# Asking for two weight slabs three steps later in the chunk stage of a hybrid decoder layer

## What was changed

In GpSimd's program the request for au1 moves from step n = 3 to n = 6, and the one for av0 from n = 6 to n = 9. What each request waits for, and the slot that it fills, stay the same. The request for av1 stays behind step 10.

```diff
@@ -1470,9 +1470,9 @@
                 if 3 <= n and 2 * (n - 3) + 3 < 16:
                     load_value(2 * (n - 3) + 2)
                     load_value(2 * (n - 3) + 3)
-                if n == 3:
+                if n == 6:
                     load("au1")
-                if n == 6:
+                if n == 9:
                     load("av0")
             load("av1")
             pool.wait_ge(S["o_mm"], at("o_mm", 7))
```

## The program it belongs to

```python
h = rmsnorm(x, norm_w)
proj = h @ w_in
a_u, a_v, a_g, b_q, b_k, b_v, b_r, b_g, x_q, x_g = jnp.split(proj, split_points(), axis=-1)
a_vn = rmsnorm(a_v, a_vnorm_w)
a_o = spatial_gating(a_u, a_vn, a_ws, a_bs)
log_a = jax.nn.log_sigmoid(b_r @ b_wa + b_ba) / GATE_TAU
o_b, s_new = gla(b_q, b_k, b_v, log_a, s0)
o_b = rmsnorm(o_b, b_onorm_w)
o_x = memory_attention(x_q, mk, mv)
branches = jnp.concatenate([a_o * silu(a_g), o_b * silu(b_g), o_x * silu(x_g)], axis=-1)
y = x + branches @ w_out
```

## Where the time went without the edit

| of the span, slowest core | |
|---|---|
| TensorE matmuls busy | 707.6 us (91%) |
| VectorE, ScalarE, GpSimd busy | 292.3, 220.3, 218.6 us |
| chain of waits that ended last, by engine | TensorE 61%, DMA 18%, ScalarE 5%, VectorE 5%, issue 5%, GpSimd 4% |
| of it, waits for the key tiles (ck) | 4% |
| of it, waits for the value tiles (cv) | 1% |
| a W slab from w_in, issue to landing | 17.4 us, median of 14 |
| a wo slab, issue to landing | 30.5 us, median of 4 |

### Its profile

How to read it: one execution, slowest core, us unless ns; L and a number is a source line. 1 busy time by engine, 2 the same in 40 slices (tenths; PEclk the granted TensorE clock), 3 DMA queues, 4 the chain that set the end, 5 groups by cost and what they waited for, 6 DMA issues and landing times.

```text
span 777.4 us, 12489 instructions; the slowest of 8 cores (755.8 to 777.4 us)
## 1 busy us (share of the span) xinstructions
PE 707.6 (91%) x4545; PEld 410.0 (53%) x4545; DVE 292.3 (38%) x513; ACT 220.3 (28%) x453; POOL 218.6 (28%) x290
## 2 busy tenths in 40 slices
PE   5878969999999999899989969889899999999995
PEld 2434446456766568565656645556565554444442
DVE  0554636674100201433342332423433354423334
ACT  3151544352112312211112333208741121112122
POOL 7241254212000301754653653314222110000001
PEclk9879999999999999999999999999999999999999
DMA  9854180795350397998768294939906902433422
GB/s 214 162 183 156 38 279 10 94 179 83 84 78 1 50 190 113 178 169 175 156 148 145 47 167 70 177 56 121 178 2 186 199 2 75 175 149 129 196 109 109
DMA packets 65518, 97.78 MB, mean 126 GB/s; under 512 B 4641, under 2 KB 51250, under 8 KB 60722
## 3 DMA queue, kind: packets, MB, share of 16 engines
q0 software_dynamic: 52080, 44.11, 40.6%
q1 hardware_dynamic: 13378, 52.87, 20.0%
HBM read 125.18 MB, written 15.89 MB: 181 GB/s over the span
## 4 chain that ended last, share of the span: by engine, by line
PE 61%; DMA 18%; ACT 5%; DVE 5%; issue 5%; POOL 4%; SPq 1%; DVEq 0%; ACTq 0%; POOLq 0%
PE P L321 19%; PE P L707 16%; PE P L327 12%; DMA ss<-S0f 9%; DMA ck<-ckT 4%; PE P L431 3%; DMA wss_f<-wsTs 2%; PE T L344 2%; PE P L334 2%; PE P L355 1%; DMA bias_s<-biasS 1%; POOL Sb L1407 1%; PE P L456 1%; PE P L690 1%; DMA cv<-cv 1%
## 5 line engine op out<-in xcount | busy, mean ns | idle before, releaser
L321 PE MATMUL P<-hT,W 128*128 128x384 bf16 x1536 | 265.5, 331 | 3.0 <-ACT branchT L777 3.0
L321 PEld LDWEIGHTS P<-hT,W 128*128 128x128 bf16 x1536 | 151.3, 100 | 100.8 <-issue 10.4
L707 PE MATMUL P<-wo,branchT 128*128 128x512 bf16 x576 | 124.6, 379 | 0.0
L327 PE MATMUL P<-W,hT 128*128 128x384 bf16 x576 | 96.5, 329 | 0.0
L707 PEld LDWEIGHTS P<-wo,branchT 128*128 128x128 bf16 x576 | 56.3, 98 | 67.5
L327 PEld LDWEIGHTS P<-W,hT 128*128 128x128 bf16 x576 | 56.6, 99 | 37.2 <-issue 1.5
L777 ACT ACTIVATE branchT<-P 128x384 bf16<-128x384 f32 x48 | 23.2, 490 | 110.6 <-PE P L321 106.4
L1249 DVE TENSOR_TENSOR ysl<-P,xres 128x512 f32<-128x512 f32 x36 | 24.9, 691 | 75.0 <-PE P L707 75.0
L334 PE MATMUL P<-ones_b,ident 128*128 128x512 bf16 x128 | 35.0, 424 | 8.7 <-POOL maskT L1323 7.6
L939 ACT ACTIVATE xres<-ysl 128x2048 f32<-128x2048 f32 x8 | 15.3, 1910 | 95.3 <-DVE ysl L1249 95.3
L1388 POOL TENSOR_SCALAR Vp<-vb,blockmask 128x768 bf16<-128x768 bf16 x16 | 38.8, 2425 | 6.5 <-PE P L545 6.5
(11 more groups left out here) (186 smaller groups left out, 853.9 us busy)
## 6 DMA issues: line engine op xcount, KB each, us to landing
W<-w_in POOLq DMA_DIRECT2D x14, 1536.0 KB, 17.4
xf<-xpre SPq DMA_DIRECT2D x8, 1024.0 KB, 9.3
xf<-xp SPq DMA_DIRECT2D x8, 1024.0 KB, 6.2
wo<-w_out POOLq DMA_DIRECT2D x4, 2048.0 KB, 30.5
xres<-xp SPq DMA_DIRECT2D x8, 1024.0 KB, 5.0
yp<-ysl SPq DMA_DIRECT2D x8, 1024.0 KB, 4.0
S0f<-s SPq DMA_DIRECT2D x16, 288.0 KB, 6.4
ss<-S0f SPq DMA_DIRECT2D x16, 288.0 KB, 4.6
```

The lines of the kernel that those rows point to most:

```text
L321: ins = pe.matmul(P[b][0:m, 0:n], lhsT=w[:, k, c0:c0 + m], rhs=act_T[:, k, t0:t0 + n], start=(k == 0), stop=(k == 15))
L327: ins = pe.matmul(P[b][:, 0:n], lhsT=act_T[:, k, t0:t0 + 128], rhs=w[:, k, c0:c0 + n], start=(k == 0), stop=(k == 15))
L707: ins = pe.matmul(P[b][:, 0:512], lhsT=branchT[:, k, t * 128:(t + 1) * 128], rhs=wo[q][:, k, :], start=(k == 0), stop=(k == 15))
```

## A guess before measuring

TensorE was taken to set the pace where the change acts, but for gaps waiting for key tiles. The terms summed to -7.7 us on this core, taken as -6.8 us overall: 771.0 us, between 767.0 and 776.0.

## Timing with the edit

The kernel now needs 0.7% less time.

The changed kernel took 771.88 us (median of 16 runs), the kernel before 778.56 us in the same comparison. The ratio is 0.993, with a 95% interval of 0.9908 to 0.9952: 0.7% faster. The ratio leaves out the slow runs (one of the changed kernel at 810 us, two of the kernel before at 824 and 860 us); its interval stands for 3.7 to 7.2 us less, and the medians lie 6.7 us apart. The profiled execution took 772.1 us, and its slowest core is core 1.

The account below looks back on a forecast made before the run.

Parts of the forecast that it names:

- Step 1: Sixth step of the chunk stage, core 6: without au1 ahead of the tenth key tile, 4.77 + 2.56 + 0.41 = 7.7 us saved.
- The clock term: Sixteen gate matmuls after the first key gap: 5.32 us against 2.76 us elsewhere, so a lowered clock adds 2.56 us.
- Step 2: Seventh step: au1 takes the place of av0, so the second key gap, 2.67 us, stays much as it is.
- Step 3: av0 behind the last value loads: its 17 us transfer fits the 25 us of free queue from 563 to 588; cost 0.
- Step 4: All cores: others wait less for keys and part of the slow clock may reappear, so -6.8 us instead of -7.7 us.
- the allowance: Reduction of the saving from 7.7 to 6.8 us, for shorter key waits on other cores and slow clock turning up elsewhere.
- The way to the other side: Late slab burst holds up bias loads after cross-attention, key gap moves and grows: 5 us more each, 780 us; slower 0.07.

## Afterwards

### Why the prediction came out as it did

**Main cause.** The kernel is 0.7% faster because one of two key tiles that the score matmuls of the sampled sequences read no longer stands behind a weight slab in GpSimd's DMA queue. With the slab au1 asked for in the fourth step TensorE waited 4.2 us in the mean of the cores (2.4 to 6.3 us) for the tenth key tile, and the way from the fifth to the sixth chunk took 17.9 us; with the slab gone it takes 12.3 us. With no slab ahead of a key load at all, both requests in the tenth step, the chunk stage came down to 95.7 us (105.8 us before, 102.4 us with the change) and the time to 0.984 of the kernel before; with two slabs ahead of one key load the wait was 15.7 us and the time 1.008. A load of 1/24 of the bytes and as many packets, issued in the old place of au1, brought no wait back. The profile thus shows and the runs confirm that it is the slab's transfer in front of the key that costs, not its issue (1.2 us) nor the number of its packets.

The Trainium skill, DMA: Bandwidth & Descriptors, section "Two DMAs through the same engine are not ordered", says that within one queue of one DMA engine descriptors start in order. By that rule a tile asked for just behind a slab starts only when the slab's share on its engine has been started; the traces agree, with the key tile landing after 16.5 us in the mean behind au1 (slab 16.4 us) and after 6.2 us behind the small load.

**Step 1: the first wait goes, worth 7.7 us on the slowest core. Right.** It was put together from the wait itself (4.77 us) and the slower matmuls behind it. Core 6, for which it was worked out, went from 109.5 to 101.9 us in the chunk stage, 7.6 us less. That close a match is in part luck: 1.2 us of it came on the way to the fifth chunk, and 1.0 us was lost behind the eighth. From fifth to sixth chunk, where the slab stood, core 6 gained 7.2 us (19.5 to 12.3 us), the 7.7 us less a wait of 0.5 us for VectorE that the key wait had hidden. The mean over the cores is 5.6 us, of which 4.2 us are wait.

The clock term is real. In the kernel before, the stretch right behind the wait had a granted clock of 0.51, that is the 1.2 GHz level, and the next 1.00, the 2.4 GHz level (core 6, stretches 464.6 to 470 and 470 to 473 us):

```profile
464.60:470.00 5.40, 5.40 (x26) 2.58 (x24) 1.06 (x4) 0.00 (x0) 0.64 (x1) 0.51 0.95 168
470.00:473.00 3.00, 3.00 (x35) 1.97 (x32) 0.42 (x4) 0.49 (x1) 1.06 (x2) 1.00 0.43 65
```

The Trainium skill, TensorE: Matmul & The Clock Gate, section "What's actually happening", says that an idle array falls to 1.2 GHz and that work releases it to 2.4 GHz; the trace agrees with 0.51 behind the 4.77 us of idleness.

**Step 2: au1 takes the place of the slab av0 in the seventh step, so the second wait stays much as it is. This step missed.** It grew from 2.4 to 4.1 us in the mean, and the way from the eighth chunk to the end of the stage from 23.6 to 26.2 us: almost half of what the first wait gave was paid back. The key request stands as far behind the slab as before (3.3 us), but the slab itself landed later, after 16.4 us instead of 14.7 us in the mean, and the key behind it after 14.55 instead of 12.75 us. The added 1.8 us of landing are the added 1.7 us of wait. In the kernel before, the eight cores issued this slab over 17.9 us, in the changed one within 10.2 us. That more cores fetch a slab at the same moment, and slow each other, fits this, but no run here isolated it, so it stays a reading. Nor is all of the growth sure to come of the change: these are single executions. With a small load added in the fourth step and au1 in the same place, the slab landed after 15.5 us and the second wait was 3.3 us; and with only av0 moved and au1 left where it was, the first wait went from 4.2 to 5.3 us with nothing changed ahead of it.

**Step 3: asking for av0 three steps later costs nothing. Right.** The slack was read from the stretch in which the queue was idle (DMA share 0.01 before, 0.04 after, the latter over 21 us). Together the cross-attention stage and the v projections came to 115.2 us before and 115.3 us after. Even with au1 in the tenth step too they did not wait for a slab.

**Step 4: other cores wait less for keys and part of the slow clock may turn up elsewhere, so 6.8 us less in all. The figure hit, and its road was another.** The others did not all wait less: core 2 stood 6.0 us and core 5 6.3 us for the tenth key tile, longer than core 6. Nor did the allowance taken off the 7.7 us stand for the wait that grew. The profiled mean over the cores fell by 3.4 us in the chunk stage, half of the forecast, while the medians of the measured time lie 6.7 us apart (3.7 to 7.2 us by the ratio). The time is that of the slowest core. In the profiled execution before, the five cores that reached the chunk stage last (after 413 us) had first waits of 3.9 to 6.3 us and a stage of 107.8 us in the mean; the three early ones had 2.4 to 2.6 us and 102.5 us. The wait was largest on just those cores that end last. After the change the five latest cores took 102.0 us. That is 5.8 us less on the cores that set the time, read from one execution of each kernel. The two slowest cores compare as 777.4 us (core 6) and 771.1 us (core 1): core 1 was 6.6 us shorter in the chunk stage and 3.5 us shorter in the v projections (53.3 against 56.8 us, where core 6 had waited for the bias tables and had slow matmuls around that wait), but it reached the chunk stage 4.0 us later. The later start does not come of the change, which acts behind it, and nothing shows that the 3.5 us do.

**The way to the other side** was a later burst of slabs that runs past the cross-attention stage and holds up the bias tables, with a key wait that only moves and grows. No wait moved, but the second one grew, by 1.7 us in the mean and not 5 us. The burst ended in the cross-attention stage: TensorE's wait behind the bias tables was at most 0.3 us in the changed kernel and at most 1.2 us even with both slabs in the tenth step, against 1.9 us on core 6 before.

### What to carry to other kernels

A queue is a line: a small tile that an engine needs within a step should not be asked for right behind a transfer that takes longer than the step's slack. Ask for large transfers whose data is wanted late once the last small tile is in the queue, and look for the slack in the stretch in which the queue is idle; here moving both slabs behind the last key load was worth 1.6% (four runs), moving them so that one still stood ahead of a key 0.7%. When the time is that of the slowest of eight cores, read such a wait on every core: in the kernel before it was twice as long on the late ones (5.2 against 2.5 us in the mean).

### What was not expected of the hardware

- In the kernel before, the slabs of 384 columns asked for in the chunk stage and right behind it landed after 12.1 to 19.1 us, by core and moment. Of them au1 took 14.0 to 14.7 us on the three cores that issued it first (436 to 438 us) and 15.8 to 19.1 us on the five that issued it between 443 and 449 us. In another execution with au1 in the same place, and only av0 moved, it took 13.8 to 20.1 us.
- A second slab behind a first delayed a key tile by 11.5 us more (26.1 us against 14.55 us from request to landing) and not by another 16 us.
- A wait for a key tile cost TensorE more than its length, by an amount that did not grow with it. The sixteen gate matmuls of 384 columns behind waits of 3.5 to 7.5 us took 3.7 to 5.3 us (2.76 us at the full clock); with two slabs ahead of the last key load, behind waits of 13.7 to 18.1 us, they took 3.7 to 5.2 us. The surplus is 0.9 to 2.6 us behind the former and 0.9 to 2.5 us behind the latter. Behind waits of under 2.7 us some groups took 4.4 us and others 2.76 us.
